# Reordering the attention blocks of a hybrid decoder step, and one copy on ScalarE

## The diff under test

Block (3, 0), the first 128 rows of the last head, moves from the seventh place to the end of the block list; the blocks between move up by one place. ScalarE's copy of the late value turns ("v_turn", 3) and ("v_turn", 4) moves from the end of its steps 9 and 11 into the middle of steps 10 and 12, behind the scaling of probabilities, the copy of the block before and the exponentials. The high part of each head becomes a step of its own on ScalarE: heads 1 and 2 in step 16, heads 3 and 0 in step 17. VectorE's low parts follow in the order 1, 2, 3, 0, at the same place of its list as before.

```diff
-    BLK = [(0, 0), (0, 1), (0, 2), (0, 4)] + [(n2, j) for j in range(3) for n2 in range(1, 4)] + [(n2, 3) for n2 in range(4)]
+    BLK = [(0, 0), (0, 1), (0, 2), (0, 4), (1, 0), (2, 0)] + [(n2, j) for j in (1, 2) for n2 in range(1, 4)]
+    BLK += [(n2, 3) for n2 in range(4)] + [(3, 0)]
...
-    ACT_AHEAD, ACT_BEHIND = {}, {5: ["v_sample", "k_sample"], 9: [("v_turn", 3)], 11: [("v_turn", 4)]}
+    ACT_AHEAD, ACT_BEHIND = {10: [("v_turn", 3)], 12: [("v_turn", 4)]}, {5: ["v_sample", "k_sample"]}
...
-    ACT_BEHIND[17] += ["att_hi"] + [("rec_square", h) for h in range(4)]
-    DVE_BEHIND[17] += ["att_lo"] + [("rec_gate", h) for h in range(4)]
+    ACT_BEHIND[16] += [("att_hi", 1), ("att_hi", 2)]
+    ACT_BEHIND[17] += [("att_hi", 3), ("att_hi", 0)] + [("rec_square", h) for h in range(4)]
+    DVE_BEHIND[17] += [("att_lo", n) for n in (1, 2, 3, 0)] + [("rec_gate", h) for h in range(4)]
...
+                def att_high(n):
+
+                    wait(act, "pv_drained", L, BLOCKS, BLOCKS - 1 if n in (1, 2) else BLOCKS)
+                    wait(act, "att_ready", L, 4, 4)
+                    act.wait_ge(S["tok_stored"], L * 144 + 144)
+                    hold(act)
+                    act.activation(att_hl[:, 0, n, :], A[:, n, :], ACT.Copy).then_inc(S["att_hi"], 1)
...
-                def att_high():
-
-                    wait(act, "pv_drained", L, BLOCKS, BLOCKS)
-                    wait(act, "att_ready", L, 4, 4)
-                    act.wait_ge(S["tok_stored"], L * 144 + 144)
-                    hold(act)
-                    for n in range(4):
-                        act.activation(att_hl[:, 0, n, :], A[:, n, :], ACT.Copy).then_inc(S["att_hi"], 1)
...
-                def att_low():
-
-                    for n in range(4):
-                        wait(vec, "att_hi", L, 4, n + 1)
-                        TT(att_hl[:, 1, n, :], A[:, n, :], att_hl[:, 0, n, :].bitcast(f32), ALU.subtract)\
-                            .then_inc(S["att_lo"], 1)
+                def att_low(n):
+
+                    wait(vec, "att_hi", L, 4, (1, 2, 3, 0).index(n) + 1)
+                    TT(att_hl[:, 1, n, :], A[:, n, :], att_hl[:, 0, n, :].bitcast(f32), ALU.subtract).then_inc(S["att_lo"], 1)
```

More of the change, by code:

```diff
@@ L1702, in rec_square @@
                     act.activation(squared(h), B[:, 8 + h, :], ACT.Square).then_inc(S["rec_squares"], 1)
-                rec_step = {"v_turn": late_v_drain, "decayed": decayed_drain, "rec_out": out_drain, "rec_square": rec_square}
+                def att_high(n):
[4 more added lines that the diff above has]
+                    act.activation(att_hl[:, 0, n, :], A[:, n, :], ACT.Copy).then_inc(S["att_hi"], 1)
+                rec_step = {"v_turn": late_v_drain, "decayed": decayed_drain, "rec_out": out_drain, "rec_square": rec_square, "att_hi": att_high}
                 def rec_steps(steps):
@@ L1710, in rec_steps @@
                             rec_step[step[0]](*step[1:])
-                        elif step == "att_hi":
-                            att_high()
                         else:
                             rec_drain((v_s if step == "v_sample" else k_s)[:, :], step, lambda ps: ps[0:NB, :])
-                def att_high():
-                    wait(act, "pv_drained", L, BLOCKS, BLOCKS)
-                    wait(act, "att_ready", L, 4, 4)
-                    act.wait_ge(S["tok_stored"], L * 144 + 144)
-                    hold(act)
-                    for n in range(4):
-                        act.activation(att_hl[:, 0, n, :], A[:, n, :], ACT.Copy).then_inc(S["att_hi"], 1)
                 def att_exps(block):
@@ L2494, in _ @@
                             "total": totals_step, "grow": grow, "grow_tail": grow_tail, "v_blk": make_v_blk,
-                            "state": state_step, "sample_state": sample_state, "rec_gate": rec_gate}
-                rec_once = {"forget_tail": forget_tail, "total_tail": total_tail, "att_lo": att_low}
+                            "state": state_step, "sample_state": sample_state, "rec_gate": rec_gate, "att_lo": att_low}
+                rec_once = {"forget_tail": forget_tail, "total_tail": total_tail}
                 def rec_steps(steps):
```

## What the kernel has to compute

```python
def mixer(x):
    h = rms_norm(x, g_mix)
    q, k, v, qi, ki, wi, qr, fr, ir, gr, ga, gb = split_columns(h @ w_in)
    # A: 8 query heads, 4 key/value heads of 64; each query attends to the top-k keys of an indexer
    att = softmax(mask_topk(q @ k.T * 64 ** -0.5)) @ v
    # B: 4 heads, state 128x128, o_t = S_t^T q_t, S_t = diag(f_t) S_{t-1} + (1 - f_t) i_t^T
    rec = rms_norm(recurrence(qr, fr, ir), g_rec) * silu(gr)
    return x + (sigmoid(ga) * (att @ w_pa) + sigmoid(gb) * (rec @ w_pb)) @ w_o
```

## Baseline

| | |
|---|---|
| time before, median of 3 runs | 2040.08 us (2037.88 to 2043.58) |
| profiled execution | 2041.88 us, span 2038.5 us |
| TensorE matmuls busy | 1942.1 us (95%) |
| TensorE weight loads busy | 1832.0 us (90%) |
| VectorE, ScalarE, GpSimd busy | 1140.3, 728.1, 756.6 us |
| share of TensorE on the chain that ended last | 79% |
| granted TensorE clock, mean | 0.974 |

### Its profile

One profiled execution on the slowest core, in us unless ns is written; L12 is line 12 of the kernel. 1 busy time (PEld: TensorE's weight loads), 2 busy tenths in 40 slices (PEclk: granted clock), 3 DMA queues, 4 the chain that ended last, 5 costly groups with the idle time before them and its releaser, 6 DMA issues.

```text
span 2038.5 us, 39517 instructions
## 1 busy us (share of the span) xinstructions
PE 1942.1 (95%) x15316; PEld 1832.0 (90%) x15316; DVE 1140.3 (56%) x2158; ACT 728.1 (36%) x1129; POOL 756.6 (37%) x418
## 2 busy tenths in 40 slices
PE   6999999998899999999999999999888999999998
PEld 5888899975799999999998879998768999999998
DVE  5577788684456442054346787987634664412531
ACT  4343232444433333222333342334453343322222
POOL 2633348200154433444465323561002444444443
PEclk9999999997899999999999999999978999999999
DMA  6332236313232332322251322453113323233322
GB/s 160 96 94 63 73 103 183 97 26 94 82 104 86 90 90 76 103 83 81 78 162 55 94 63 74 132 160 92 54 42 100 113 84 93 82 93 104 93 69 87
DMA packets 310124, 188.81 MB, mean 93 GB/s; under 512 B 15992, under 2 KB 295768, under 8 KB 308976
## 3 DMA queue, kind: packets, MB, share of 16 engines
q1 hardware_dynamic: 300368, 160.31, 27.5%
q0 software_dynamic: 4224, 16.78, 2.4%
q10 hardware_dynamic: 5408, 10.03, 1.4%
HBM read 167.27 MB, written 17.97 MB: 91 GB/s over the span
## 4 chain that ended last, share of the span: by engine, by line
PE 79%; DVE 9%; issue 5%; POOL 3%; ACT 3%; DMA 0%; DVEq 0%; POOLq 0%; SPq 0%; ACTq 0%
PE acc L864 64%; PE work L823 2%; PE work L1257 2%; POOL w_lo L707 2%; PE work L1205 1%; POOL k_sel L774 1%; PE acc L1173 1%; PE work L1006 1%; DVE std L1935 1%; PE work L1287 1%; PE acc L1280 1%; PE work L1071 1%; DVE sc L2136 1%; DVE mix L2587 1%; PE work L1109 1%
## 5 line engine op out<-in xcount | busy, mean ns | idle before, releaser
L707 POOL TENSOR_TENSOR w_lo<-raw,w_hi 128x1024 fp32r<-128x1024 f32 (+3 forms) x290 | 623.4, 2150 | 1164.3 <-ACT w_hi L1452 1159.7
L864 PE MATMUL acc<-normed,w_hi 128*128 128x268 f32 (+2 forms) x5568 | 941.6, 290 | 8.5 <-POOL w_lo L707 4.7
L864 PEld LDWEIGHTS acc<-normed,w_hi 128*128 128x128 f32 x5568 | 781.4, 190 | 34.4 <-issue 24.6
L1452 ACT ACTIVATE w_hi<-raw 128x1024 fp32r<-128x1024 f32 (+1 forms) x286 | 289.0, 1011 | 902.4 <-PE acc L864 902.4
L864 PE MATMUL acc<-normed,w_lo 128*128 128x268 f32 (+2 forms) x2784 | 576.9, 287 | 0.0
L864 PEld LDWEIGHTS acc<-normed,w_lo 128*128 128x128 f32 x2784 | 436.4, 189 | 0.0
L864 PE MATMUL acc<-hidden,w_hi 128*128 128x268 f32 (+1 forms) x1408 | 228.9, 284 | 0.0
L864 PEld LDWEIGHTS acc<-hidden,w_hi 128*128 128x128 f32 x1408 | 195.0, 188 | 0.0
L864 PE MATMUL acc<-hidden,w_lo 128*128 128x268 f32 (+1 forms) x704 | 143.0, 284 | 0.0
L2624 DVE TENSOR_TENSOR hidden<-act_f,hidden 128x536 f32 (+1 forms) x44 | 92.1, 2094 | 52.2 <-ACT hidden L1825 52.2
L2617 DVE TENSOR_TENSOR silu<-silu,rnorm 128x536 f32<-128x536 f32 (+1 forms) x44 | 83.5, 1898 | 59.2 <-ACT silu L1822 59.2
(11 more groups left out here) (346 smaller groups left out, 2649.8 us busy)
## 6 DMA issues: line engine op xcount, KB each, us to landing
raw<-in_w_in_dram SPq DMA_DIRECT2D x90, 512.0 KB, 4.2
raw<-in_w_gu_dram SPq DMA_DIRECT2D x88, 512.0 KB, 3.7
raw<-in_w_down_dram SPq DMA_DIRECT2D x32, 384.0 KB, 3.3
raw<-in_w_down_dram SPq DMA_DIRECT2D x32, 320.0 KB, 3.1
raw<-in_w_o_dram SPq DMA_DIRECT2D x16, 512.0 KB, 3.8
gate_scratch<-gate_out ACTq DMA_DIRECT2D x16, 268.0 KB, 3.2
normed<-gate_scratch SPq DMA_DIRECT2D x2, 2144.0 KB, 9.0
gate_scratch<-gate_out ACTq DMA_DIRECT2D x16, 260.0 KB, 3.2
```

The source lines that it names most:

```text
L707: pool.tensor_tensor(w_lo[s][:, 0:kt, :], raw[slot][:, 0:kt, :], w_hi[s][:, 0:kt, :].bitcast(f32), ALU.subtract).then_inc(lo_done, 1)
L864: mm = pe.matmul(acc[o][:, half, 0:count], w[s][:, k, :], mov[:, part, k0 + k, t0:t0 + count], start=start and n == 0, stop=stop and n == ...
L1452: act.activation(w_hi[slot % 2][:, 0:kt, :], raw[slot][:, 0:kt, :], ACT.Copy).then_inc(hi_done, 1)
```

## A guess before measuring

The prediction took the attention chain, where TensorE waits for ScalarE and VectorE, as the bound. Gains of 3.8 and 0.7 us per layer made 9 us in all, taken as 8.5: 2031.5 us, range 2026 to 2038.

## On the chip

The edit saved 0.54% of the run time.

The changed kernel takes 2028.9 us (median of 3 runs, 2027.95 to 2028.95) against 2040.08 us before: ratio 0.9946, 95% interval 0.9927 to 0.9965. It is 11.2 us faster; 8.6 us were forecast.

A forecast was written before the change was run, and what follows sets the result against it.

The forecast's parts named there:

- two copies that ScalarE takes later: Late value turns in the attention stage: TensorE's whole 1.9 us pause goes at two turns, 3.8 us per layer.
- the block order as a net gain of 0.7 us per layer: Attention stage: savings at the last block less the cost of wider earlier blocks, net 0.7 us per layer.
- a shorter end: Last block, needing one quarter of the keys: about 1.4 us of scores and 2.0 us of transposes, copies and products go.
- wider blocks at three places: Blocks at three earlier places become one key tile wider, costing about 0.9 us a place, 2.7 us per layer.
- No gain from high parts per head: Before the projection: TensorE's 4.14 us wait is set by VectorE's four low parts after its last state step; no gain.
- The rival of the prediction: Attention stage: wider blocks cost their full chain and the turn's copy delays the next transposed copy; about 2043 us, slower 0.04.
- The forecast of 9 us: Both layers' attention stages: 3.8 plus 0.7 is 4.5 us per layer, 9 us in all, taken as 8.5.

## Looking back

### Why the prediction was right, and which of its terms were not

**The result.** The forecast was 2031.5 us, 2026 to 2038, with 0.60 for faster. The kernel went from 2040.08 to 2028.9 us, ratio 0.9946 (0.9927 to 0.9965): inside the range and on the side forecast.

**The main cause: two copies that ScalarE takes later.** The copy of a late value turn stood in ScalarE's list ahead of the scaling of the next block's probabilities, whose inputs were long there, and of the copy of the previous block's output; TensorE waited 1.90 us twice in each layer until all were through. The prediction took 3.8 us per layer for these waits. With the two copies moved alone, the kernel took 2020.9 against 2041.6 us, ratio 0.9905 (0.9886 to 0.9923): the mechanism was right. TensorE's idle time in both attention stages fell by 7.3 us (34.2 to 26.9), close to the 7.6 counted. The Trainium skill says in "TensorE: Matmul & The Clock Gate", Part 1, in the section on the architecture, that ScalarE's queue is strictly first in, first out; the trace agrees, since before the change ScalarE stood idle 5.62 us in front of that copy while the scaling waited behind it, and after the change the scaling starts 0.5 us after the instruction ahead of the turn, where it had started 6.7 us after it.

**The term that was missing: the granted clock.** With the copies moved alone, the two stages became 18.3 us shorter (273.75 to 255.45), and 11.0 of these are a part that the prediction had no term for: TensorE's busy time fell from 239.6 to 228.6 us for the same instructions, and the granted clock rose from 0.86 and 0.85 to 0.90 and 0.92. In the first layer of the kernel before, the clock had fallen to half level (0.50, 1.2 GHz) ahead of the first wait of 1.90 us, so this wait did not make it fall; but it stayed there for 10 us, and with the copies moved, where it fell in the same step, it was back at 2.4 GHz after little more than 3 us. The Trainium skill says in "TensorE: Matmul & The Clock Gate", under "What's actually happening", that a monitor gates the array's clock by how busy it has been; the trace agrees with that for the moved copies (less idle time, a higher clock) and not for the block order of the next paragraph, which had less idle time and a lower clock.

**The step that failed: the block order as a net gain of 0.7 us per layer.** The prediction set a shorter end (1.4 and 2.0 us) against wider blocks at three places (2.7 us), all at one clock. At the end of the first layer, 1.2 us of the scores went (1.93 to 0.73 us, both in stretches at about half level) and 1.5 us of the transposes, copies and products (2.9 to 1.4), 2.7 of the 3.4 us counted. TensorE's idle time shrank by about the net that was forecast: 26.9 to 25.3 us over both layers when the order was added to the moved copies. But the busy time grew from 228.6 to 236.0 us, at a granted clock of 0.88, and the kernel with copies and order took 2028.4 us, 7.4 more than with the copies alone. On the kernel before, the order alone gave a ratio of 0.9988 (0.9976 to 1.0). So a part forecast as a small gain, with no loss in time by itself, gives back more than a third of what the moved copies bring when it is put on top of them.

**No gain from high parts per head: right.** TensorE's wait before the projection stayed at 4.14 to 4.15 us, and leaving these parts out gave the same time (ratio 0.994 against 0.9946). That VectorE's order sets the wait was shown by putting two of its low parts ahead of its last state step: 2.89 us in both layers.

**Why the sum came out.** The forecast of 9 us was a count of waits, and 8.9 us of TensorE's idle time in the two stages went. The clock added about 11 us on the moved copies and took about 8 back with the rest of the change, which leaves 2.9 us less busy time; that these nearly cancel is luck, not foresight.

**The rival of the prediction did not come about.** The moved copy did not delay the next block's transposed copy so that TensorE waited for it: the scores and products behind the transposes run on with no wait.

**What stays open.** Why the clock is lower when the order comes on top of the moved copies. Filling half of the wait for VectorE ahead of one short step (1.4 and 1.55 us, to about 0.8) with unneeded matmuls went with a clock of 1.00 over the 24 us around it in the second layer, where it had been 0.79, but brought the kernel no clear time (ratio 0.9935). With the narrow block in front of the four widest, instead of behind them, most of the loss was gone (2023.0 us, ratio 0.9919), but not by a clear interval.

### What to carry to other kernels

In a stage that is a chain of short steps, look for an instruction that waits for late work and stands in an in-order list ahead of ready work that another engine needs; moving two such copies back by half a step brought 20 us here. Measure the parts of a change alone: here the best part brought 20.6 us without the rest, and the whole change 11.2. And when waits of TensorE are counted, look at the granted clock beside them, because busy time is not a constant.

### What the runs showed of the hardware

With the two copies moved alone, the clock was worth more than the waits. With two waits of 1.9 us per layer the granted clock was 0.86 and 0.85 over stages of 136 and 138 us; with the copies moved it was 0.90 and 0.92, worth 11.0 us of busy time beside 7.3 us of idle time. Six transposes of 128x128 took 0.82 us at the full level and 1.49 us at the half level, both in the changed kernel:

```profile
465.88 0.82 PE L825 MATMUL work<-cst,E 128*128 128x128 f32 x6
...
473.63 1.49 PE L825 MATMUL work<-cst,raw 128*128 128x128 f32 x6
```

The clock fell behind shorter waits too: in the kernel before it went to half level at 469.9 us, 1.4 us after a wait of 1.25 us. The spread of one and the same kernel goes the same way: runs of the kernel before lay between 2036.5 us at a mean granted clock of 0.976 and 2044.7 us at 0.972.
